# Output copies of the attention pairs on ScalarE, and five selection rounds taken ahead of the pairs

## What was changed

`FIRST_CHOICE` goes from 3 to 8, so that pairs 3 to 7 have no selection round, and the rotation before the last two takes six rounds in place of one. ScalarE copies the outputs of pairs 0 to 27, that of pair p-4 in its turn p, behind the exponentials of pair p and ahead of the copy of the transposed probabilities of pair p-2. VectorE had copied that same output at the start of its turn p, before it reduced the scores of pair p. The outputs of pairs 28 to 31 stay with VectorE.

```diff
-        OUT_SPLIT, FIRST_CHOICE = len(PAIRS) - 8, 3
+        OUT_SPLIT, FIRST_CHOICE = len(PAIRS) - 8, 8
...
+            def output(p):
+                kind, i, hp = PAIRS[p]
+                act.wait_ge(pv_out_ps, p + 1)
+                act.activation(OA[:, (0 if kind == "mla" else 4) + hp, i * P:(i + 1) * P], PS[:, 2 + p % 2, 2 * P:3 * P], ACT.Copy)\
+                    .then_inc(oa_ready, 1)
+
             for p in range(len(PAIRS) + 2):
                 if 1 < p < len(PAIRS):
                     exponentials(p)
+                if 4 <= p < len(PAIRS):
+                    output(p - 4)
                 if p >= 2:
                     copy_transposed(p - 2)
...
-            for n, rounds in zip(range(FIRST_QS, len(ROTATIONS)), (3, 3, 3, 3, 2, 2, 2, 1, 1, 0, 0)):
+            for n, rounds in zip(range(FIRST_QS, len(ROTATIONS)), (3, 3, 3, 3, 2, 2, 2, 1, 6, 0, 0)):
                 rotate(n)
                 select(rounds)
...
             for p, (kind, i, hp) in enumerate(PAIRS):
-                if p >= 4:
-                    output(p - 4)
                 nk = keys(i)
...
             assert chosen[0] == ROUNDS_TO[-1]
+            dve.wait_ge(oa_ready, len(PAIRS) - 4)
             output(len(PAIRS) - 4)
```

## The program it belongs to

```python
# 8 causal heads (mla) and 8 heads (dsa) that see only the top k keys of an index score
def one_block(args):                       # for each block of 128 queries; mla
    s = jnp.einsum('bqhd,bkhd->bhqk', qb, k) * scale
    s = jnp.where(causal, s, -jnp.inf)
    p = jax.nn.softmax(s, axis=-1)
    return jnp.einsum('bhqk,bkhd->bqhd', p, v)

def one_block(args):                       # dsa
    score = jnp.einsum('bqh,bqhk->bqk', wib, jax.nn.relu(logits))
    score = jnp.where(causal[None], score, -jnp.inf)
    _, sel = lax.top_k(score, topk)        # topk = 128
    ...                                    # then the same softmax and product over the chosen keys
    return jnp.einsum('bhqk,bqkhd->bqhd', p, v_sel)

o = jnp.concatenate([o_mla, o_dsa], axis=-1) @ w_o
```

## Where the time went without the edit

| what | value |
| --- | --- |
| median of 3 runs | 1656.17 us (1655.67 to 1657.12) |
| profiled execution: its time, its span | 1658.87 us, 1657.1 us |
| busy over the span | PE 97%, DVE 60%, ACT 44%, POOL 29% |
| chain that ended last | PE 87%, DVE 7%, ACT 2% |
| 1140 to 1150 us (first pairs) | PE 9.71, DVE 9.38, ACT 6.93 us busy of 10 |
| 1150 to 1170 us | PE 17.97, DVE 18.53, ACT 12.91 us busy of 20 |
| 1170 to 1190 us | PE 19.79, DVE 18.62, ACT 14.38 us busy of 20 |
| 1210 to 1230 us (last pairs) | PE 18.83, DVE 12.71, ACT 16.34 us busy of 20 |
| one selection round over 400 keys on DVE | 0.57 (MAX8) + 0.09 + 0.56 us (MATCH_REPLACE8) |
| one output copy on DVE (L2769, x32) | 0.27 us |

### Its profile

The page is one execution under the profiler, slowest core; times in us unless marked ns, Lnnn a source line. Parts: engine busy times, 40 slices in busy tenths (PEclk is TensorE's granted clock), DMA queues, the critical chain, the costliest instruction groups (busy, mean ns, idle before and its releaser), DMA issues.

```text
span 1657.1 us, 24669 instructions
## 1 busy us (share of the span) xinstructions
PE 1614.5 (97%) x10008; PEld 1287.4 (78%) x10008; DVE 988.8 (60%) x1485; ACT 725.6 (44%) x1128; POOL 474.3 (29%) x169
## 2 busy tenths in 40 slices
PE   9999999999999997999999999998999999999998
PEld 7778688887788886878887886775778888888887
DVE  4356635786999999983563555978874222222133
ACT  4482433334566567755343333336763322222122
POOL 2221124342000000000434441234773344334332
PEclk9999999999999999999999999999999999999999
DMA  5232012335655554546643342222003323332332
GB/s 178 77 102 77 27 52 88 90 102 146 152 144 136 135 151 114 123 139 212 226 135 118 96 102 80 81 63 83 2 8 95 102 78 101 102 86 79 95 88 86
DMA packets 271382, 172.01 MB, mean 104 GB/s; under 512 B 91931, under 2 KB 249974, under 8 KB 271142
## 3 DMA queue, kind: packets, MB, share of 16 engines
q1 hardware_dynamic: 259664, 150.49, 32.6%
q10 hardware_dynamic: 11158, 18.08, 3.2%
q0 software_dynamic: 448, 1.88, 0.3%
HBM read 144.87 MB, written 16.78 MB: 98 GB/s over the span
## 4 chain that ended last, share of the span: by engine, by line
PE 87%; DVE 7%; ACT 2%; issue 1%; SPq 1%; DMA 1%; ACTq 0%; POOL 0%; DVEq 0%; POOLq 0%
PE PS L745 25%; PE PS L746 24%; PE PS L747 24%; PE PS L1357 1%; PE PA L974 1%; PE PS L1345 1%; PE PA L998 1%; PE PA L1097 1%; PE PA L1307 1%; PE PA L1099 1%; DVE ring_lo L2158 1%; PE PA L1002 1%; PE PA L1085 1%; PE PS L1061 1%; SPq L2973 1%
## 5 line engine op out<-in xcount | busy, mean ns | idle before, releaser
L2896 POOL TENSOR_TENSOR ring_lo<-ring,ring_hi 128x2048 fp32r<-128x2048 f32 (+2 forms) x90 | 395.2, 4391 | 1093.1 <-ACT ring_hi L1507 1090.5
L1507 ACT ACTIVATE ring_hi<-ring 128x2048 fp32r<-128x2048 f32 (+2 forms) x121 | 221.1, 1828 | 217.6 <-PE PS L747 167.6
L746 PE MATMUL PS<-U3l,ring_hi 128*128 128x512 f32 x352 | 139.9, 397 | 0.0
L745 PE MATMUL PS<-U3h,ring_hi 128*128 128x512 f32 x352 | 139.4, 396 | 0.0
L747 PE MATMUL PS<-U3h,ring_lo 128*128 128x512 f32 x352 | 138.9, 395 | 0.0
L2839 DVE TENSOR_TENSOR SF<-PS,rs 128x512 f32<-128x512 f32 x22 | 15.2, 692 | 162.7 <-PE PS L747 162.7
L745 PE MATMUL PS<-HT5h,ring_hi 128*128 128x512 f32 x256 | 106.1, 415 | 0.0
L747 PE MATMUL PS<-HT5h,ring_lo 128*128 128x512 f32 x256 | 101.9, 398 | 0.0
L746 PE MATMUL PS<-HT5l,ring_hi 128*128 128x512 f32 x256 | 101.9, 398 | 0.0
L2059 ACT ACTIVATE SF<-SF 128x512 f32<-128x512 f32 x22 | 13.9, 632 | 171.0 <-DVE SF L2839 171.0
L2158 DVE TENSOR_TENSOR ring_lo<-ring,ring_hi 128x2048 fp32r<-128x2048 f32 x31 | 70.5, 2287 | 21.6 <-ACT ring_hi L1507 21.4
(11 more groups left out here) (501 smaller groups left out, 4065.9 us busy)
## 6 DMA issues: line engine op xcount, KB each, us to landing
ring<-in_gla_w_in SPq DMA_DIRECT2D x20, 1024.0 KB, 5.2
ring<-in_s_w_in SPq DMA_DIRECT2D x16, 1024.0 KB, 5.9
ring<-in_s_w_glu SPq DMA_DIRECT2D x16, 1024.0 KB, 5.7
ring<-in_w_gate SPq DMA_DIRECT2D x22, 512.0 KB, 4.0
ring<-in_w_up SPq DMA_DIRECT2D x22, 512.0 KB, 5.2
ring<-in_w_down SPq DMA_DIRECT2D x16, 704.0 KB, 4.6
ring<-in_w_in SPq DMA_DIRECT2D x9, 1024.0 KB, 5.8
ring<-in_gla_w_out SPq DMA_DIRECT2D x8, 1024.0 KB, 5.6
```

The source lines that it names most:

```text
L745: pe.matmul(dst, w[0], x[0], start=start, stop=False)
L746: pe.matmul(dst, w[0], x[1], start=False, stop=False)
L1507: act.activation(ring_hi[:, n % NSLOT, 0:plan.size[n]], ring[:, n % NSLOT, 0:plan.size[n]], ACT.Copy)\
L2896: pool.tensor_tensor(ring_lo[:, n % NSLOT, at], ring[:, n % NSLOT, at], ring_hi[:, n % NSLOT, at].bitcast(F32), ALU.subtract).then_inc(wlo ...
```

## A guess before measuring

TensorE was taken to set the end in the last pairs, so stalls there stay: 14.8 us lost less 2.3 gained is 12.5 us slower, 1668.7 us, range 1664.5 to 1673.5.

## On the chip

Slower: a run takes 1.3% more time than it did.

The changed kernel took 1677.08 us, median of 4 runs (1675.65 to 1681.89); the kernel before took 1656.54 us beside it (4 runs, 1655.67 to 1657.12). The ratio is 1.0128, interval 1.0113 to 1.0142: 20.5 us slower. I had forecast 1668.7 us, 1664.5 to 1673.5. The direction was right, the size too small.

The account below looks back on a forecast made before the run.

Parts of the forecast that it names:

- The main cause: Steps 26 to 31: TensorE waits for ScalarE's output copy behind the newest exponentials, about 2.65 us in four steps, 14.8 us in all.
- TensorE's clock after the stall: Work behind the waits of steps 26 to 31: the prediction has no term for a lower clock there.
- the gain in the early pairs: Pairs 4 to 14: freeing VectorE returns at most TensorE's gaps, some 3 us; 2.3 us counted as gained.
- that loss: Early pairs: ScalarE's copy lengthens the way from scores to copied transposes and takes back part of the gain; no separate size.
- The moved rounds: Before the first query rotation: five rounds, about 6.3 us, fit into VectorE's 9.55 us DMA wait and cost nothing.

## Looking back

### Why the prediction was too low

**The main cause, foreseen.** In step p TensorE computes the scores of pair p and then transposes the probabilities of pair p-2. For the pairs of 528 keys these transposes write into the PSUM bank from which output p-4 must first be copied. The change made the kernel 20.5 us slower (1677.08 against 1656.54 us) because ScalarE makes that copy behind the exponentials of pair p. The exponentials need the scores that TensorE has just finished, so in steps 26 to 31 it stands still through reduction, two exponentials and the copy. The profile shows six waits of 2.59 to 2.61 us; the prediction said 2.65. Net of the 1.0 us of waits that they replace they cost 14.6 us; it said 14.8. Another 0.4 us is a new wait ahead of the output projection. With the copies moved alone, the selection rounds left in place, the kernel took 1678.5 us; with the copy merely put ahead of the exponentials, on the same engine, 1655.8 us against 1655.7 before. The Trainium skill's PSUM — Partial Sum Buffer, section "Engine vs sequencer instructions", calls the queues of ScalarE and VectorE strict FIFO; the trace agrees: in step 26 the 0.25 us copy of an output whose products were done at 1194.76 us starts at 1198.98 us, when the second exponential is done.

**The failed step: TensorE's clock after the stall was put at nothing.** The prediction took the work behind each wait at the durations of the kernel before. In the profiled execution three of the six groups of ten transposes took 2.20 to 2.37 us in place of 1.26 to 1.31, and the products behind them 1.58 to 1.79 in place of 1.09 and 1.31: 4.4 us in all. The granted clock was 0.74 on average in the three stretches that hold them and 1.00 in those between, where 1.00 is the full 2.4 GHz and 0.50 would be 1.2 GHz; the kernel before had 1.00 throughout its last pairs. With discarded transposes put into the stalls, the waits nearly unchanged (2.55 to 2.57 us), all six groups took 1.31 us, the granted clock was 1.00, the profiled pairs took 4.5 us less than in the changed kernel, and the kernel took 1672.3 us, 16.7 us more than the kernel before beside it in place of 20.5. So this part is shown to be the clock and not a second wait. Counted from 1656.54 us, 16.7 us more would be 1673.2 us (an estimate, as the two were timed on different occasions), just inside the stated range of 1664.5 to 1673.5. TensorE: Matmul & The Clock Gate, in the Trainium skill, section "What's actually happening", says that the gate in front of the array goes by how busy TensorE has been; by that rule filled stalls keep the clock, and the trace agrees. How many of the six stalls are followed by slow work differs: three in one profile of the changed kernel, four with the copies alone. Whether that makes the spread of the changed kernel's times (1675.65 to 1681.89 us, at mean granted clocks from 0.991 down to 0.987) is not shown: beside it the kernel before stayed within 1.5 us, but on the chip of the experiments it spread over 4.4 us itself.

**The term that was too large: the gain in the early pairs.** The prediction gave 2.3 us back for relieving VectorE, whose work ended the chain from pair 4 to 14, and took the gaps of TensorE there as what could be won. The changed kernel won nothing: from the first scores to the start of those of step 26 it took 70.39 us against 70.19. With the rounds alone moved, this stretch took 69.76 us, and with rounds and copies moved but the copy put ahead of the exponentials 69.28. So relieving VectorE was worth 0.9 us here, and putting the copy behind the exponentials took 1.1 us back. The prediction named that loss and gave it no size. It can be seen in the changed kernel's timeline of all engines:

```profile
1134.90 0.25 ACT L2031 ACTIVATE OA<-PS 128x128 f32<-128x128 f32 x1
1135.06 0.58 ACT L2018 ACTIVATE PT<-PS 128x512 f32<-128x512 f32 x1
...
1135.69 0.65 PE L1345 MATMUL PS<-con,PB 128*128 128x128 f32 x4 [0.28 <-ACT PT L2018]
```

The output copy (L2031) stands ahead of the copy of the transposed probabilities (L2018), for which TensorE waits 0.28 us. Waits of 0.28 and 0.20 us of the same kind follow at 1139.61 and 1144.31 us. With the copy ahead of the exponentials these three are not there. The 0.9 us are less than 2.3 because the gaps did not close: the longest, 0.99 us, comes behind a round over 400 keys and VectorE's masking of the chosen keys (0.37 and 0.58 us), which the change leaves there; it is 1.00 us with the rounds alone moved and 0.88 with rounds and copies. And among the first pairs, from 1140 to 1150 us, TensorE was busy 9.71 of 10 us before, so hardly anything stood behind VectorE to be freed. Some 0.5 us were lost again in the last pairs, 0.4 of them in waits (0.22 to 0.57 us ahead of four groups of transposes and 0.30 ahead of the output projection, where the kernel before had 0.48 and 1.02): with the copy ahead of the exponentials the pairs took 100.84 us in all, against 101.22 before.

**The moved rounds were free, as forecast.** With the rounds alone moved the kernel took 1655.70 us against 1655.69. VectorE's idle time before the first query rotation shrank from 9.55 to 2.97 us, 6.6 us. The durations that the prediction added up give 6.1 us for five rounds, not its 6.3; in the trace each round starts 1.29 us behind the one before, which makes 6.4 us.

**The sum.** The forecast had 14.8 of waits less 2.3 gained, 12.5 us. The profile had 15.0 of waits (14.6 in the last pairs and 0.4 ahead of the projection), 4.4 of clock, and 0.4 ahead of them: 19.8 of the 19.9 us by which the pairs grew. The error of the forecast is the clock's 4.4 us and 2.7 us at the gain that did not come, with 0.2 us at the waits.

### What to carry to other kernels

When a copy moves to another engine, look at what stands ahead of it in that engine's queue: a copy of 0.25 us cost 2.6 us each time because it was put behind work that needs the newest result of the engine that waits for it. Moving it up by one statement removed the whole loss, at the same load. Where a change makes TensorE stand still between short bursts, take the work behind the stalls at both clock levels and widen the range upwards; and price the relief of an engine by the next limit, which here left 0.9 us up to the last pairs and 0.4 us over all of them.

### What the hardware showed that was not expected

The granted clock fell in a stretch where TensorE was busy 34.1 of 50.7 us, with single pauses of at most 2.6 us, and did so after some pauses and not others of the same length. It was 0.90 over the whole stretch, 0.74 in three parts of it and 1.00 in the rest. Transposes of 1.28 us followed the waits of steps 27, 28 and 30, and 2.20 to 2.37 us those of steps 26, 29 and 31. What tells the two apart was not tried. Discarded work of 2.13 to 2.19 us inside each pause kept it at 1.00.
